# A two-layer decoder trunk on one core: down weights with two rows to a partition, tokens copied contiguously

## What was changed

The down weights of an expert are loaded with rows 2p and 2p+1 on partition p (before: rows p and p+128), and the silu product is transposed by its even and its odd columns to fit. `u` is written with depth outermost, so the copies of the gathered tokens are contiguous. The turning of the combine weights moves behind the first expert's products in the first lot, the halves of the tokens are waited for one by one, and the maximum over the ranks moves from `route` to `count_rounds`. The rank product uses another bank, and there are more `keep_warm` matmuls, some of them behind the rank product.

```diff
@@ -369,7 +369,7 @@
                 B.plan(("uT", l, "ffn", b), 4 + b)
             for tt in range(TT):
                 B.plan(("route", l, tt), tt)
-            B.plan(("rank", l), 2)
+            B.plan(("rank", l), 0)
             upto.append(list(B.uses))
 
 
@@ -496,15 +496,14 @@
                                       rstd_row.unsqueeze(1).broadcast_to([P, 2, T]), ALU.mult)
             B.release(ins, ("in1", i))
 
-        def by_depth(hf):
-
-            return xt.rearrange("s (k d) -> s d k", k=KD)[:, HD * hf:HD * (hf + 1), :]
+        def xt_half(hf):
+
+            return xt[:, hf * HALF:(hf + 1) * HALF]
 
         def act_tokens(act, q, it):
 
             act.wait_ge(q.x_moved, it * 4 + 2)
-            nc.scalar.activation(by_depth(1), bank[3][:, :].rearrange("s (d k) -> s d k", k=KD),
-                                 ACT.Copy).then_inc(q.xt1_ready, 1)
+            nc.scalar.activation(xt_half(1), bank[3][:, :], ACT.Copy).then_inc(q.xt1_ready, 1)
 
         def act_lots(act, q, it0, some):
             for g in some:
@@ -594,13 +593,15 @@
 
             src = B.read(dve, ("rank", l))
             for i in range(2):
-                marked(rank, i, lambda tt: src[:, tt * EXPERTS:(tt + 1) * EXPERTS])
+                ins = marked(rank, i, lambda tt: src[:, tt * EXPERTS:(tt + 1) * EXPERTS])
+            step(dve, ins)
+
+        def count_rounds(dve, V, l, step):
+
+            src = B.read(dve, ("rank", l))
             ins = V.tensor_reduce(st[:, 14:15], src[:, TT * EXPERTS:(TT + 1) * EXPERTS], AX.X, ALU.max)
             B.release(ins, ("rank", l))
             B.taken(dve, ("rank", l))
-
-        def count_rounds(dve, V, l, step):
-
             step(dve, V.tensor_scalar(rn[:, 0:ROUNDS - 1], c("limits"), st[:, 14:15], None, ALU.is_lt))
             step(dve, V.tensor_reduce(st[:, 15:16], rn[:, 0:ROUNDS - 1], AX.X, ALU.add))
             V.tensor_scalar(nrounds[:, :], st[:, 15:16], 1.0, None, ALU.add).then_inc(sem("rounds_known"), 1)
@@ -655,18 +656,26 @@
         def dve_tokens(dve, V, q, it):
 
             dve.wait_ge(q.x_moved, it * 4 + 1)
-            V.tensor_copy(by_depth(0), bank[2][:, :].rearrange("s (d k) -> s d k", k=KD)).then_inc(q.xt0_ready, 1)
+            V.tensor_copy(xt_half(0), bank[2][:, :]).then_inc(q.xt0_ready, 1)
 
         def dve_turned(dve, V, q, g, it):
 
             gain = par[:, PAR[f"gffn{q.l}"][0]:PAR[f"gffn{q.l}"][1]]
-            dve.wait_ge(q.w_turned, it + 1)
-            V.tensor_copy(wT[:, g % 2, :], bank[1][:, T:2 * T]).then_inc(q.w_ready, 1)
+
+            def weights_turned():
+                dve.wait_ge(q.w_turned, it + 1)
+                V.tensor_copy(wT[:, g % 2, :], bank[1][:, T:2 * T]).then_inc(q.w_ready, 1)
+
+            late = q in main and g == 0
+            if not late:
+                weights_turned()
             for hf in range(2):
                 dve.wait_ge(q.x_moved, it * 4 + (hf + 3))
                 ks = slice(4 * hf, 4 * hf + 4)
                 V.tensor_tensor(xg[:, ks, :], bank[2 + hf][:, :].rearrange("p (k s) -> p k s", k=4),
                                 gain[:, ks].unsqueeze(2).broadcast_to([P, 4, P]), ALU.mult).then_inc(q.x_ready, 1)
+            if late:
+                weights_turned()
 
         def dve_lots(dve, V, q, it0, some):
 
@@ -712,6 +721,9 @@
                     ins = mm_(bank[2 + hf][:, :], sel[:, tt, :], u[:, tt, hf * HALF:(hf + 1) * HALF],
                               tt == 0, tt == TT - 1)
                 ins.then_inc(q.x_moved, 1)
+
+        def pe_turn_weights(pe, q, it):
+
             pe.wait_ge(q.wsel_built, it + 1)
             for tt in range(TT):
                 for i in range(2):
@@ -720,9 +732,8 @@
 
         def pe_turn_tokens(pe, q, it):
 
-            pe.wait_ge(q.xt0_ready, it + 1)
-            pe.wait_ge(q.xt1_ready, it + 1)
             for hf in range(2):
+                pe.wait_ge((q.xt0_ready, q.xt1_ready)[hf], it + 1)
                 for k in range(4):
                     ins = nc.tensor.transpose(bank[2 + hf][:, k * P:(k + 1) * P],
                                               xt[:, (4 * hf + k) * P:(4 * hf + k + 1) * P], ident)
@@ -730,16 +741,19 @@
 
         def pe_split_experts(pe, q, it):
 
-            for hf in range(2):
-                pe.wait_ge(q.x_ready, it * 2 + hf + 1)
             for e in range(LOT):
                 q.landed(pe, 0, e, it)
                 w = q.weights(0, e).rearrange("p (w k f) -> p k w f", w=2, k=KD)
                 for k in range(KD):
+                    if e == 0 and k % 4 == 0:
+                        pe.wait_ge(q.x_ready, it * 2 + k // 4 + 1)
                     cg = SLOTS * (k % 4)
                     ins = mm_(bank[4 + e][cg:cg + SLOTS, :].rearrange("p (w f) -> p w f", w=2),
                               xg[:, k, e * SLOTS:(e + 1) * SLOTS], w[:, k], k < 4, k >= 4)
                 q.used(ins, 0, e)
+                if e == 0:
+                    pe_turn_weights(pe, q, it)
+            pe.wait_ge(B.free[0], upto[q.l][0])
             for e in range(LOT):
                 pe.wait_ge(sem("part_ready"), q.l * LOT + e + 1)
                 ins = mm_(bank[0][e * SLOTS:(e + 1) * SLOTS, :], c("stack"), part[e], True, True)
@@ -751,6 +765,8 @@
                 it = it0 + g
                 if g == 0:
                     pe_tokens(pe, q, it0)
+                    if q not in main:
+                        pe_turn_weights(pe, q, it0)
                     pe_turn_tokens(pe, q, it0)
                 if q in main and g == 0:
                     pe_split_experts(pe, q, it)
@@ -770,9 +786,10 @@
                                 q.used(ins, g, e)
                 if g + 1 < LOTS:
                     pe_tokens(pe, q, it + 1)
+                    pe_turn_weights(pe, q, it + 1)
                 pe.wait_ge(q.hs_ready, it + 1)
                 for j in range(2):
-                    ins = nc.tensor.transpose(bank[1][:, j * P:(j + 1) * P], hs[:, j * P:(j + 1) * P], ident)
+                    ins = nc.tensor.transpose(bank[1][:, j * P:(j + 1) * P], hs.rearrange("s (p j) -> s j p", j=2)[:, j, :], ident)
                 ins.then_inc(q.hs_turned, 1)
                 if g + 1 < LOTS:
                     pe_turn_tokens(pe, q, it + 1)
@@ -816,10 +833,10 @@
                         one = src[l, g * LOT + j:g * LOT + j + 1].rearrange("e (p k) f -> p (e k f)", k=KD)
                         sp.dma_start(half[:, w, :], one).then_inc(landed, 16)
                 else:
-                    half = slot.rearrange("p (e j n) -> p e j n", e=2, j=2)
+                    half = slot.rearrange("p (e n) -> p e n", e=2)
                     for e in range(2):
                         i = g * LOT + 2 * (j - LOT) + e
-                        one = w_down[l, i:i + 1].rearrange("e (j p) d -> p (e j) d", p=P)
+                        one = w_down[l, i:i + 1].rearrange("e (p j) d -> p (e j d)", p=P)
                         sp.dma_start(half[:, e], one).then_inc(landed, 16)
 
             def expert_loads(l):
@@ -997,7 +1014,9 @@
                                      scale=1.0 / D).then_inc(sem("std_ready"), 1)
                 act.wait_ge(sem("rstd_ready"), i + 1)
                 for tt in range(TT):
-                    nc.scalar.activation(u[:, tt, :], h[:, tt, :], ACT.Copy, scale=st[:, 4 + tt:5 + tt])\
+                    nc.scalar.activation(u[:, tt, :].rearrange("p (k d) -> p d k", k=KD),
+                                         h[:, tt, :].rearrange("p (d k) -> p d k", k=KD), ACT.Copy,
+                                         scale=st[:, 4 + tt:5 + tt])\
                       .then_inc(sem(f"u{tt}_ready"), 1)
 
             def swa_values(tt):
@@ -1639,7 +1658,7 @@
                 turn_half(l, "ffn", 1, 1)
                 routed(1, 0)
                 routed(1, 1)
-                keep_warm(6, bank[7])
+                keep_warm(10, bank[7])
                 for tt in range(TT):
                     pe.wait_ge(sem(f"u{tt}_ready"), l + 1)
 
@@ -1651,7 +1670,8 @@
                 mm(o[:, 2 * EXPERTS:3 * EXPERTS], ones, mem[:, 0, :], True, False)
                 ins = mm(o[:, 2 * EXPERTS:3 * EXPERTS], ones, mem[:, 1, :], False, True)
                 B.written(ins, ("rank", l))
-                for b in range(8):
+                keep_warm(4, bank[7])
+                for b in range(1, 8):
                     pe.wait_ge(B.free[b], upto[l][b])
 
                 pe_lots(pe, main[l], LOTS * l, range(LOTS - 1))
```

## The program it belongs to

```
def hier_moe(u, ...):                      # u: 256 x 1024, normalised
    ...                                    # combine: 256 x 32, two nonzero per token
    def chunk(args):
        xc, cc = args
        h = jax.nn.silu(jnp.einsum('nd,edf->nef', xc, w_gate)) * jnp.einsum('nd,edf->nef', xc, w_up)
        h = h * cc[..., None].astype(h.dtype)
        return jnp.einsum('nef,efd->nd', h, w_down)     # w_gate, w_up: 32 x 1024 x 256, w_down: 32 x 256 x 1024
```

## Baseline

| what | value |
|---|---|
| median of 3 runs | 720.47 us (717.9 to 1037.14) |
| the profiled execution: its own time, its span | 719.93 us, 718.0 us |
| TensorE matmul busy | 607.2 us, 85% of the span |
| VectorE, ScalarE busy | 264.6 us, 127.4 us |
| DMA bytes, mean rate over the span | 240.74 MB, 335 GB/s |
| packets of the queue that loads weights | 39296, 233.04 MB |
| gate, up, down loads | 64 each, 1024 KB each |
| chain that ended last, by engine | PE 55%, DMA 22%, SPq 15%, DVE 4% |

### Its profile

How to read it: one execution, slowest core, us unless ns; L and a number is a source line. 1 busy time by engine, 2 the same in 40 slices (tenths; PEclk the granted TensorE clock), 3 DMA queues, 4 the chain that set the end, 5 groups by cost and what they waited for, 6 DMA issues and landing times.

```text
span 718.0 us, 8307 instructions
## 1 busy us (share of the span) xinstructions
PE 607.2 (85%) x3310; PEld 315.7 (44%) x3310; DVE 264.6 (37%) x744; ACT 127.4 (18%) x294; POOL 13.7 (2%) x16
## 2 busy tenths in 40 slices
PE   8999897999984967758999999996999885785954
PEld 6887545333431313212875874454433331331321
DVE  2547625355423315032211525426434450522304
ACT  2145503211100101001103323222210010100102
POOL 1310000000000000000000000000000000000000
PEclk9999998899998889889999999998999997988989
DMA  9996089599999999999974123197799999999991
GB/s 337 425 388 246 9 313 422 195 420 414 420 415 416 418 413 421 414 416 423 413 291 186 54 87 152 62 386 315 303 420 415 416 420 416 418 415 417 418 405 77
DMA packets 41663, 240.74 MB, mean 335 GB/s; under 512 B 3888, under 2 KB 4384, under 8 KB 23568
## 3 DMA queue, kind: packets, MB, share of 16 engines
q1 hardware_dynamic: 39296, 233.04, 79.8%
q0 software_dynamic: 1792, 6.62, 2.5%
q10 hardware_dynamic: 528, 0.44, 0.2%
HBM read 239.01 MB, written 4.51 MB: 339 GB/s over the span
## 4 chain that ended last, share of the span: by engine, by line
PE 55%; DMA 22%; SPq 15%; DVE 4%; issue 2%; ACT 1%; DVEq 0%; ACTq 0%
PE bank L1352 31%; PE bank L705 21%; DMA ring<-in_up 18%; SPq L817 8%; SPq L823 7%; DMA ring<-in_down 3%; DMA ring<-in_stream 1%; PE bank L1363 1%; PE bank L727 1%; PE bank L1543 1%; PE bank L1545 0%; PE bank L1544 0%; DVE uT L668 0%; DVE ring L1228 0%; DVE scratch L554 0%
## 5 line engine op out<-in xcount | busy, mean ns | idle before, releaser
L705 PE MATMUL bank<-ring,uT 128*32 128x512 f32 x1024 | 128.3, 655 | 75.0 <-DMA ring<-in_up 73.0
L705 PEld LDWEIGHTS bank<-ring,uT 128*32 128x32 f32 x1024 | 38.5, 119 | 162.0 <-issue 157.7
L1352 PE MATMUL bank<-uT,ring 128*128 128x256 f32 x400 | 89.6, 382 | 0.2
L1352 PEld LDWEIGHTS bank<-uT,ring 128*128 128x128 f32 x400 | 75.1, 190 | 11.7 <-issue 1.2
L680 DVE TENSOR_TENSOR silhs<-silhs,bank 128x256 f32<-128x256 f32 x16 | 6.7, 421 | 199.1 <-ACT silhs L523 199.1
L705 PE MATMUL bank<-u,sel 128*128 128x512 f32 x128 | 64.7, 653 | 5.2 <-DVE sel L643 5.2
L705 PE MATMUL bank<-uT,wT 128*128 128x512 f32 x128 | 63.0, 615 | 0.2
L705 PE MATMUL bank<-ring,hT 128*32 128x512 f32 x512 | 58.3, 595 | 1.5 <-DMA ring<-in_down 1.0
L1352 PE MATMUL bank<-ring,u 128*128 128x512 f32 x128 | 57.8, 600 | 0.0
L523 ACT ACTIVATE silhs<-bank 128x256 f32<-128x256 f32 x16 | 6.1, 383 | 257.9 <-PE bank L705 257.8
L696 DVE TENSOR_TENSOR h<-h,bank 128x512 f32<-128x512 f32 x64 | 44.0, 688 | 16.3 <-PE bank L705 16.3
(11 more groups left out here) (161 smaller groups left out, 537.0 us busy)
## 6 DMA issues: line engine op xcount, KB each, us to landing
ring<-in_gate SPq DMA_DIRECT2D x64, 1024.0 KB, 19.6
ring<-in_up SPq DMA_DIRECT2D x64, 1024.0 KB, 20.1
ring<-in_down SPq DMA_DIRECT2D x64, 1024.0 KB, 22.7
ring<-in_stream SPq DMA_DIRECT2D x12, 2048.0 KB, 26.9
bias_rows<-short_rows POOLq DMA_DIRECT2D x2, 1536.0 KB, 27.4
ring<-bias_rows POOLq DMA_DIRECT2D x2, 1024.0 KB, 16.1
h<-in_x SPq DMA_DIRECT2D x2, 512.0 KB, 4.8
ring<-in_stream SPq DMA_DIRECT2D x2, 512.0 KB, 7.7
```

The lines of the kernel that those rows point to most:

```text
L705: return nc.tensor.matmul(o, lhsT, rhs, start=start, stop=stop, **kw)
L1352: return carry(nc.tensor.matmul(o, lhsT, rhs, start=start, stop=stop, **kw))
```

## Measured

The kernel now needs 1.6% less time.

The changed kernel takes 707.5 us (median of 4 runs, 706.2 to 709.34) against 719.95 us before: a ratio of 0.9838 with a 95% interval of 0.9803 to 0.9873, so some 12 us less. (One run of the kernel before, 1037.14 us, was disturbed: it is in that median, which is 719.43 us without it, and not in the ratio.) The profiled execution took 706.2 us itself; its span is 704.3 us, where before it was 718.0.

A forecast was written before the change was run, and what follows sets the result against it. The prediction took the weight stream to bound the mixture of experts: 4.9 us less in each of two layers, 9.8 us, plus half of 1.3 us from the stream; 720.5 less 10.4 gives 710 us, between 704 and 717.

The forecast's parts named there:

- the queue stands still until the first slot is free: Mixture of experts: the weight queue stands still at 3 GB/s between the full ring and the first freed slot.
- the end comes earlier by what the reload does: Each of two layers: bringing the first slot forward brings the end as much earlier; 4.9 us, twice.
- the added idle-time products hold the clock: Eight token products of the first lot: at the full clock they take 2.7 us less than 6.38 us.
- contiguous copies and work by halves: From ScalarE's copy through the first expert's products: about 2 us to go; the copy itself falls from 1.05 to about 0.60.
- the first layer behaves like the second: Condition for counting the 4.9 us found in the second layer twice, 9.8 us in all.
- Moving the maximum over the ranks out of the path: Path to the first reload: leaving out the maximum and the weights' turning together gives about 0.2 us.
- The term that was mis-sized: Weight stream: larger down-weight packets worth 1% of a third of some 400 us, 1.3 us, counted at half.
- The strongest way to the other side: Clock not held through the rank step, strided u writes delay the gather 2 us a layer, down loads 1% slower: about 722 us.

## Looking back

### Why the prediction came out inside its range, and which term was mis-sized

The main cause of the gain of some 12 us (719.95 to 707.5) is that the first slot of the weight ring comes free earlier in each layer: the first reload (the load into that slot) follows the first of the eight products that gather the first lot's tokens by 6.96 us in both layers, where it took 11.78 and 11.64, and the stream of weights behind it makes up little of a delay. With ten products that compute nothing put ahead of the first expert's, the reload came 4.3 us later in each layer, 8.6 in all, and the time rose by 7.3 us. In the traces the last addition starts 13.65 us earlier than before: 10.49 of it (5.68 in the first layer, 4.81 in the second) lie ahead of the reloads and 3.16 behind them; the forecast had 9.8 and 0.65.

- That the queue stands still until the first slot is free, and that the end comes earlier by what the reload does, held. The prediction said 4.9 us a layer; from the first token product to the reload the traces show 4.82 and 4.68, and with what came ahead of the token products 5.68 and 4.81.
- That the added idle-time products hold the clock, for 2.7 us, held: the eight token products fell from 6.52 and 6.38 to 3.67 us. With the idle-time products of before, TensorE stood idle for some 2.5 us ahead of the rank product (short matmuls of the router) and again ahead of the gather, the granted clock was 0.50 (its lower level, 1.2 GHz) in the stretch of the gather, and the kernel took 711.45 us, 4.0 more. The Trainium skill ("TensorE: Matmul & The Clock Gate", What's actually happening) says that the clock has only these two levels and is set by how busy the engine has been of late; the trace agrees, at 0.50 and 1.00.
- That contiguous copies and work by halves take 2 us out of the path behind the token products held as well: 1.97 us in each layer. With layout and order undone, the reload came later by just that; the kernel lost twice as much (8.4 us, at 715.92), and a gap of 3.08 us in TensorE's products in the last lot of its first layer is the larger part of the rest.
- That the first layer behaves like the second was a little short: its rank product took 1.89 us before and takes 1.05 now, which makes up nearly all of the 0.86 us by which its token products come earlier (0.13 in the second layer). The prediction had no such term. With the idle-time products of before, and in every other kernel with one part put back, the rank product took 1.05 us as well; what shortened it was not found.
- Moving the maximum over the ranks out of the path gave about 0.1 us a layer: from the rank product's end to the first token product it took 2.58 us in both layers before and takes 2.48 and 2.47 now. The forecast had 0.2 for this and the weights' turning together.
- The term that was mis-sized is the stream's. The prediction took the larger down packets to be worth 1% of a third of the stream, 1.3 us, and counted half. The rate dips from about 420 to 408 GB/s, 3% in about a third of a lot, and so 1% of the whole: the mean rate over 180 us is 421 GB/s now and was 417. With the down weights alone put back the kernel took 710.32 us, 2.8 more, and the two stretches from the reload to the layer's last addition were 4.5 us longer together. The Trainium skill ("DMA: Bandwidth & Descriptors", Why small descriptors are slow (HBM only)) puts a fixed cost of about three cycles on each packet; worked out for 4 KB against 8 KB at the 32 bytes a cycle that it gives, an estimate, that is 131 cycles against 129.5 for the same bytes, about 1%. The trace agrees in the direction; between the same stretches of the two kernels it shows 2.4% (409 GB/s against 419) and 0.7% (413 against 416).
- The strongest way to the other side had the strided writes of `u` delay the gather. They nearly doubled, from 2.19 to 3.90 us for the two, but ended at 118.75 us in the first layer, ahead of the router's members (which token goes to which expert) at 120.5, and nothing in the trace waits for them.

Put back one at a time, the packets cost 2.8 us, the idle-time products 4.0 and layout and order 8.4. That is 15.2 and not some 12. By the reload the idle-time products are the larger part (5.9 us against 3.9 for layout and order); most of what layout and order cost beyond that goes with the gap, whose cause was not found.

### What to carry to other kernels

Where a full ring of buffers waits for its first consumer, as here, the critical path is the whole preparation of that consumer, however little of the span it takes; count the time from the last load to the first reload, and shorten that. Hold the clock through the short waits in it, and do the first piece of work on the first half of the data. Look at the rate of a saturated queue in stretches shorter than its period: a sag of 3% in a third of them was only 417 against 421 GB/s in the mean here, and worth about 3 us.

### What the runs showed of the hardware

- With a saturated queue, the stretches in which the 4 KB packets of the down weights land run at 409 to 413 GB/s; with 8 KB packets the same stretches run at 416 to 419, and the mean over 180 us is 421 instead of 417.
- Writing with a step (of 128 elements, in float32) was slower on ScalarE and VectorE: 512 elements to a partition took ScalarE 1.05 us with the step and 0.60 without, and VectorE 1.04 and 0.69.
- TensorE stopped inside a run of products for 1.56 to 3.08 us with no wait in the profile that accounts for it; that happened in the last lot of the first layer, in three kernels of eight, and that layer took 2.4 to 4.3 us longer behind its reload than in the changed kernel. Each time a 16 KB packet of an instruction queue had moved, and the products went on 1.4 to 1.6 us after its end; that the one makes the other is not shown.
